# Two of six modulation parts: weights summed on VectorE, partitions added on TensorE

## The edit

For parts 2 and 3 VectorE multiplies each of the eight row tiles by the condition's column and adds it to a sum of 128 x 1024 (`ada_terms`), two tiles behind each of four units for part 2 and all eight behind the next unit for part 3. TensorE then adds over the partitions with a stationary operand of ones, four matmuls a part, ahead of the first scores (`ada_sums`). The two sums lie in the memory of the Toeplitz rows (`TOEP`), so the load of these waits for `ada_sums`; slabs of parts 2 and 3 are released by VectorE's last term. Part 3 has bank columns of its own. Parts 4 and 5 move from pairs 5 and 8 to pairs 4 and 7; VectorE reads parts 2 to 5 at pairs 0, 1, 4 and 7.

```diff
--- before.py
+++ after.py
@@ -148,9 +148,11 @@
         BIAS2 = area(0, 4, TT, T)
         GGF = area(2048, D)
         GGM = area(3072, D)
+        ADA_SUM = {2: area(0, D), 3: area(D, D)}
 
         SCORE_BANKS = ((0, 1), (5, 6))
         ADA_BANK = (6, 6, 7, 7, 7, 7)
+        ADA_COLUMN = (0, 0, 0, QC, 0, 0)
         TOEP = area(0, 8, T)
         QT = [area(4096, 4, T), area(6144, 4, T)]
         KTT = [area(5120, 4, T), area(7168, 4, T)]
@@ -418,7 +420,7 @@
 
         release = {}
         for n, g in enumerate(ADA):
-            release[g] = (sem("ada_rows_mm"), n + 1)
+            release[g] = (sem("ada_terms"), KT * (n - 1)) if n in ADA_SUM else (sem("ada_rows_mm"), n + 1)
         for p, (slab, *_) in enumerate(pieces):
             release[slab] = (sem("split_low"), p + 1)
         release[WFA] = release[WFA + 1] = (sem("branches_mm"), KT)
@@ -661,7 +663,7 @@
             pool.wait_ge(sem("trow_out"), 16)
             for half in CUM_PARTS:
                 pool.memset(half.bitcast(F32), 0.0).then_inc(sem("cum_zero"), 1)
-            pool.wait_ge(sem("forget_log"), 1)
+            pool.wait_ge(sem("ada_rows_mm"), 4)
             load(TOEP, bass.AP(tensor=toeplitz_dram.tensor, offset=toeplitz_dram.offset,
                                ap=[[1, P], [384, 8], [1, T]]), "toep_in")
 
@@ -1144,6 +1146,18 @@
                                  w[:, k, t * QC:(t + 1) * QC] if wide else mixed[:, k, :, t, :], start=k == 0, stop=k == KT - 1)
                 ins.then_inc(sem("ada_rows_mm"), 1)
 
+            def ada_sums(part):
+
+                pe.wait_ge(sem("ada_terms"), KT * (part - 1))
+                mixed = ADA_SUM[part].rearrange("p (j t i) -> p j t i", j=KT, t=QUARTERS)
+                for t in range(QUARTERS):
+                    dst = PS[CH * t:CH * (t + 1), ADA_BANK[part], ADA_COLUMN[part]:ADA_COLUMN[part] + QC]
+                    if part == 2:
+                        ins = mm(dst, ones[:, 0:CH], ADA_SUM[part][:, t * QC:(t + 1) * QC], start=True, stop=True)
+                    else:
+                        ins = mm(dst.rearrange("p (j i) -> p j i", j=KT), ones[:, 0:CH], mixed[:, :, t, :], start=True, stop=True)
+                ins.then_inc(sem("ada_rows_mm"), 1)
+
             pe.wait_ge(sem("vec_in"), 16 * 8)
             pe.wait_ge(sem("k_in"), 16)
             nc.tensor.transpose(PS[:, 7, 0:R_END], VROWS, ident[0:R_END, 0:R_END]).then_inc(sem("opening_mm"), 1)
@@ -1183,6 +1197,8 @@
             unit_products(FORGET_SUM, m1[0], (HTH1, HTL))
 
             pe.wait_ge(sem("att_ready"), 2)
+            for part in ADA_SUM:
+                ada_sums(part)
             pe.wait_ge(sem("unit_A"), m1[1])
             pe.wait_ge(sem("unit_D"), m1[2])
             pe.wait_ge(sem("mask_in"), 32)
@@ -1233,7 +1249,7 @@
                 ins.then_inc(sem("att_turned"), 1)
 
             pairs = NHEAD // 2
-            parts_at = {1: 2, 3: 3, 5: 4, 8: 5}
+            parts_at = {4: 4, 7: 5}
             for p in range(pairs + 1):
                 if p < pairs:
                     scores(p)
@@ -1604,6 +1620,20 @@
                 dve.wait_ge(sem("hid_high"), n + 1)
                 v.tensor_tensor(HL[:, n % FT, :], tile, HH[:, n % FT, :], ALU.subtract).then_inc(sem("hid_low"), 1)
 
+            def ada_terms(part, k0, k1):
+
+                done_before = KT * (part - 2)
+                if k0 == 0:
+                    slab_wait(dve, ADA[part])
+                w = slab_view(ADA[part])
+                for k in range(k0, k1):
+                    if k == 0:
+                        ins = v.tensor_scalar(ADA_SUM[part], w[:, k, :], COND[:, k:k + 1], None, ALU.mult)
+                    else:
+                        dve.wait_ge(sem("ada_terms"), done_before + k)
+                        ins = stt(ADA_SUM[part], w[:, k, :], COND[:, k:k + 1], ADA_SUM[part], ALU.mult, ALU.add)
+                    ins.then_inc(sem("ada_terms"), 1)
+
             def copy_units(u0, u1):
                 waiting = None
                 for u in units[u0:u1]:
@@ -1771,7 +1801,7 @@
                 dve.wait_ge(sem("ada_rows_mm"), part + 1)
                 dve.wait_ge(sem("gb_in"), 128 * (n + 1))
                 b, g = GB[n][:, 0, :], GB[n][:, 1, :]
-                link(v.tensor_tensor(b, PS[:, ADA_BANK[part], 0:QC], b, ALU.add))
+                link(v.tensor_tensor(b, PS[:, ADA_BANK[part], ADA_COLUMN[part]:ADA_COLUMN[part] + QC], b, ALU.add))
                 v.tensor_tensor(b, b, g, ALU.mult).then_inc(sem("ada_row"), 1)
 
             def ada_cols(part):
@@ -1780,7 +1810,7 @@
                 n = {0: 1, 1: 2, 3: 3, 4: 4}[part]
                 if n > 1:
                     dve.wait_ge(sem("ada_cols"), n - 1)
-                v.transpose(TURNED, PS[:, ADA_BANK[part], 0:QC]).then_inc(sem("ada_row"), 1)
+                v.transpose(TURNED, PS[:, ADA_BANK[part], ADA_COLUMN[part]:ADA_COLUMN[part] + QC]).then_inc(sem("ada_row"), 1)
                 dve.wait_ge(sem("ada_row"), part + 1)
                 bias = VC[:, R_ADA + 8 * part:R_ADA + 8 * part + 8]
                 dst = AB[:, 8 * (n - 1):8 * n]
@@ -1830,13 +1860,19 @@
             high, low = (half[0:8] for half in CUM_PARTS)
             link(v.tensor_scalar(high, PS[0:8, 7, 0:T], -1.0, None, ALU.mult))
             stt(low, PS[0:8, 7, 0:T], -1.0, high, ALU.mult, ALU.subtract).then_inc(sem("att_ready"), 1)
-            copy_units(FORGET_SUM, m1[0])
+            dve.wait_ge(sem("opening_D"), 3)
+            for u in range(FORGET_SUM, m1[0] - 2):
+                copy_units(u, u + 1)
+                ada_terms(2, 2 * (u - FORGET_SUM), 2 * (u - FORGET_SUM) + 2)
+            copy_units(m1[0] - 2, m1[0] - 1)
+            ada_terms(3, 0, KT)
+            copy_units(m1[0] - 1, m1[0])
 
             def mix_low(j):
                 dve.wait_ge(sem("mix_high"), j + 1)
                 v.tensor_tensor(HTH[:, j, :], PS[:, MIX_BANK[j], 0:T], MIXH[:, j, :], ALU.subtract).then_inc(sem("mix_low"), 1)
 
-            parts_at = {1: (ada_row, 2, 0), 3: (ada_cols, 3), 5: (ada_cols, 4), 8: (ada_row, 5, 1)}
+            parts_at = {0: (ada_row, 2, 0), 1: (ada_cols, 3), 4: (ada_cols, 4), 7: (ada_row, 5, 1)}
             split_at = {4: 0, 6: 2, 7: 3}
             for p in range(NHEAD // 2 + 1):
                 if p >= 1:
```

## The program it belongs to

```python
cond = jax.nn.silu(c)                               # (1, 1024)
mod = cond @ w_ada[l] + b_ada[l]                    # w_ada: 1024 x 6144
sh_m, sc_m, gt_m, sh_f, sc_f, gt_f = jnp.split(mod, 6, axis=-1)   # parts 0..5
h = rms_norm(x, g_pre_mix[l]) * (1 + sc_m) + sh_m   # parts 1, 0
proj = h @ w_in[l]                                  # q, k, v of 8 + 8 heads, forget gates
...                                                 # causal attention, forget bias / relative bias
x = x + gt_m * rms_norm(mix @ w_out[l], g_post_mix[l])            # part 2
h = rms_norm(x, g_pre_ffn[l]) * (1 + sc_f) + sh_f                 # parts 4, 3
y = moe_ffn(h, ...)                                 # 32 experts, top 4
x = x + gt_f * rms_norm(y, g_post_ffn[l])                         # part 5
...                                                 # second block: ffn, fourier + differential attention, ffn
```

## Baseline

| what | value |
|---|---|
| time, median of 3 runs | 1727.37 us (1722.57 to 1728.58) |
| the profiled execution's span | 1724.9 us |
| TensorE busy | 1482.1 us (86%) |
| VectorE busy | 740.2 us (43%) |
| ScalarE busy | 454.2 us (26%) |
| DMA over the span | 549.35 MB, mean 318 GB/s |
| modulation matmuls, all six parts (L1143) | 384 records, median 379 ns, first at 27.2 us, last at 163.9 us |

### Profiler output for the unedited kernel

The page is one execution under the profiler, slowest core; times in us unless marked ns, Lnnn a source line. Parts: engine busy times, 40 slices in busy tenths (PEclk is TensorE's granted clock), DMA queues, the critical chain, the costliest instruction groups (busy, mean ns, idle before and its releaser), DMA issues. The chain is left out here.

```text
span 1724.9 us, 26401 instructions
## 1 busy us (share of the span) xinstructions
PE 1482.1 (86%) x10287; PEld 853.4 (49%) x10287; DVE 740.2 (43%) x1420; ACT 454.2 (26%) x872; POOL 24.1 (1%) x48
## 2 busy tenths in 40 slices
PE   4999888887798999769977666759999999999998
PEld 3986622232232333213322111228888878888887
DVE  4736532423242232313322131337774546466764
ACT  2435310000010010000100000026553536265653
POOL 2002000000000000000000000000000000000000
PEclk9999999999899999899998888889999999999999
DMA  9849699999999999999999999972465731155460
GB/s 351 342 173 368 271 378 425 425 426 424 427 425 426 426 416 407 427 425 427 424 427 424 428 424 427 424 315 101 171 235 197 291 123 49 49 207 195 156 258 25
DMA packets 69014, 549.35 MB, mean 318 GB/s; under 512 B 6001, under 2 KB 6778, under 8 KB 44250
## 3 DMA queue, kind: packets, MB, share of 16 engines
q1 hardware_dynamic: 66392, 542.67, 76.6%
q0 software_dynamic: 1744, 3.53, 0.7%
q10 hardware_dynamic: 690, 0.48, 0.1%
HBM read 545.59 MB, written 1.07 MB: 317 GB/s over the span
## 5 line engine op out<-in xcount | busy, mean ns | idle before, releaser
L1326 PE MATMUL PS<-ring,arena 128*32 128x512 f32 x2768 | 345.3, 638 | 88.0 <-DMA ring<-in_w_gate_up 84.0
L1036 PE MATMUL PS<-ht_pair,weights_high 128*128 128x512 f32 x832 | 289.8, 392 | 3.0 <-DVE weights_low L1599 1.7
L1599 DVE TENSOR_TENSOR weights_low<-ring,weights_high 128x1024 fp32r<-128x1024 f32 x204 | 247.9, 1220 | 94.9 <-ACT weights_high L713 94.8
L1968 DVE TENSOR_SCALAR arena<-PS 128x256 f32<-128x256 f32 x47 | 19.9, 424 | 523.9 <-PE PS L1326 523.9
L1326 PEld LDWEIGHTS PS<-ring,arena 128*32 128x32 f32 x2768 | 86.0, 114 | 319.7 <-issue 185.7
L713 ACT ACTIVATE weights_high<-ring 128x1024 fp32r<-128x1024 f32 x204 | 214.3, 1057 | 88.8 <-PE PS L1032 88.7
L713 ACT ACTIVATE arena<-PS 128x256 f32<-128x256 f32 (+2 forms) x237 | 100.7, 432 | 514.9 <-PE PS L1383 345.2
L1038 PE MATMUL PS<-ht_pair,weights_low 128*128 128x256 f32 x832 | 232.8, 280 | 0.0
L1036 PEld LDWEIGHTS PS<-ht_pair,weights_high 128*128 128x128 f32 x832 | 155.7, 187 | 38.2 <-issue 4.0
L713 ACT ACTIVATE arena<-arena 128x256 f32<-128x256 f32 (+2 forms) x113 | 45.7, 405 | 452.0 <-DVE arena L1968 447.6
L1038 PEld LDWEIGHTS PS<-ht_pair,weights_low 128*128 128x128 f32 x832 | 157.2, 189 | 0.0
(11 more groups left out here) (275 smaller groups left out, 1587.0 us busy)
## 6 DMA issues: line engine op xcount, KB each, us to landing
ring<-in_w_gate_up SPq DMA_DIRECT2D x117, 2048.0 KB, 34.0
ring<-in_w_down SPq DMA_DIRECT2D x54, 2048.0 KB, 34.7
ring<-in_w_ada SPq DMA_DIRECT2D x6, 4096.0 KB, 17.0
ring<-in_w_in SPq DMA_DIRECT2D x6, 4096.0 KB, 13.0
arena<-in_w_gate_up SPq DMA_DIRECT2D x11, 2048.0 KB, 35.0
arena<-in_w_down SPq DMA_DIRECT2D x10, 2048.0 KB, 36.1
ring<-in_ffn_wg SPq DMA_DIRECT2D x4, 4096.0 KB, 13.9
ring<-in_ffn_wu SPq DMA_DIRECT2D x4, 4096.0 KB, 17.2
```

The source lines that it names most:

```text
L1036: mm(PS[:, bank, :].rearrange("p (a t) -> p a t", a=2), high, HT_PAIR[:, :, k, :], start=first, stop=False, skip_group_check=True)
L1326: ins = mm(PS[CH * t:CH * (t + 1), c % INL, :].rearrange("p (u n) -> p u n", u=2), XTE[b][c % INL][:, KT // 2 * half + k, :], w[:, k % 2, ...
L1599: v.tensor_tensor(low, w, high, ALU.subtract).then_inc(sem("split_low"), 1)
```

## Forecast, written ahead of the run

TensorE was taken to bound the stretch ahead of and in attention, the weight stream the experts. The terms -7.4 + 0.5 + 5.2 + 2 made +0.3 us, hence 1727 us, range 1721 to 1733.

## Measured

Run time stayed within half a per cent, up by 0.35%.

The changed kernel takes 1732.7 us (median of 8 runs, 1729.85 to 1735.19) beside 1726.53 us for the kernel before on the same chip. The ratio is 1.0035, 95% interval 1.0023 to 1.0048: 6 us slower, give or take 2. The profiled execution has a span of 1733.0 us, 8.1 us more than the one of the kernel before (1724.9); it was the slowest of the eight.

A forecast was written before the change was run, and what follows sets the result against it.

The forecast's parts named there:

- The sum: Whole kernel: -7.4 for removed matmuls, +0.5 partition sums, +5.2 delay, +2 clock, giving +0.3 us, which is nothing.
- The delay of the scores: Ahead of first scores: 19.3 us of VectorE passes, gaps take 8.6 and about 5.5, some 5.2 us delay the scores.
- The gain of the removed matmuls: Pair loop on TensorE: removing two modulation parts, 4.21 us each, gives about 3.2 and 4.2, together 7.4 us.
- The failed step: Pair 1: transposes at 126.34 could not begin before VectorE's normalization ended at 123.05, so removal gives only about 3.2 us.
- The clock: Start of attention: TensorE idles about 6 us instead of about one, and the lower granted clock loses 1 to 3 us more.
- The last pair: End of attention: the prediction has no term for parts 4 and 5 moving to pairs 4 and 7.
- The named way to slower: Fifth pair: scores wait some 8 us for Toeplitz rows loaded only behind the sums, giving 1737 us; slower 0.10.
- a microsecond lost in attention moves the end by about one: Attention to kernel end: TensorE is busiest, the experts behind live on the weight stream, so attention's microseconds carry through about one-to-one.

The follow-up runs named there:

- the first filler: 19 spare matmuls between the two partition sums, ahead of the first scores, added to the changed kernel: 1729.13 us, ratio 1.0025 to the kernel before.

## Afterwards

### Why the prediction was wrong

The prediction was no change (1727 us, 1721 to 1733); the kernel became 6 us slower, ratio 1.0035. The main cause: the change opened idle stretches on TensorE, ahead of the scores and ahead of the last two pairs' final matmuls, and they cost more in waiting and in granted clock than the removed matmuls gave back. In the two profiled executions the output projection behind attention starts 7.4 us later (173.0 against 165.7 us). That splits into three terms: +4.9 us until the first scores, -0.7 us over the loop of pairs, +3.2 us behind the last scores. The loop's -0.7 is a gain of 4.0 us by the removed matmuls and a loss of 3.3 us by the clock. The sum had said 5.7 for the delay with the partition sums, -7.4 for the matmuls, 2 for the clock and nothing for the last pair. So two of its steps failed, the worth of the removed matmuls (3.4 us too high) and the missing last pair (3.2 us).

- **The delay of the scores was sized right.** It said VectorE's 19.3 us of terms would fill 14 us of idle time and delay the scores by 5.2 us, and the partition sums would take another 0.5. They came 4.9 us later in all, TensorE idling 4.5 us until VectorE's last term. With part 2 alone on VectorE the scores started at 114.1 us, on time: all of this delay is part 3's eight terms (10 us in one block) in front of the last copy.
- **The gain of the removed matmuls was too large: 7.4 us said, about 4 there at full clock.** Two executions with the clock at 1.00 through the loop of pairs show it: with both parts off TensorE, but 2.9 us of spare matmuls put in pair 1, the loop took 37.5 us; with parts 2 and 3 on TensorE it took 41.5 us. The failed step is part 2, said to give 3.2 us: it filled the wait for the first softmax. The prediction read that wait's end from a trace in which the clock stood at 0.50 there; at full clock the first transposes began 9.0 us behind the first scores with part 2 and 8.4 us without it, so it gave 0.6 us. (Part 3 was said to give nearly 4.2 us; its matmuls took 3.66.) With part 2 alone moved TensorE idled 2.96 us in its place, the clock fell, and the projection began only 0.7 us earlier than before.
- **The clock was named, and its cost came out at the upper end: 1 to 3 us said, 2 to 3.3 measured.** In the changed kernel it was at the lower of its two levels (0.50) for about 20 us. The loop over pairs took 43.8 us (42.6 with parts 4 and 5 moved back), and 37.5 us with both idle stretches filled as well: 5 to 6 us, against the 3 us that a shorter drop cost the kernel before. Filling only the stretch ahead of the scores just moved the drop to the next one, and brought the projection 2.3 us forward. Filling that one as well raised the clock from 0.57 to 1.00 in 126 to 138 us, brought the projection another 3.9 us forward and took the time, as a ratio to the kernel before, from 1.0024 to 0.9986 (1728.0 to 1724.3 us).
- **The last pair was missed.** The sum had no term for parts 4 and 5 moving to pairs 4 and 7. Part 5, between the transposes of pair 6 and its products, had filled the wait for ScalarE's copy of these transposes, which comes only behind the exponentials of the last pair. Now part 5 stands ahead of both; TensorE idles 2.05 us there and does the products of pair 6 and the transposes of pair 7 at half clock, so that the section takes 10.0 us instead of 6.8. Putting both parts back gave 3.8 us by the times (ratio 1.0013 instead of 1.0035, give or take 3 us). The same move in the kernel before cost 2.8 us (1.0016, interval 1.0002 to 1.003).
- **The named way to slower did not happen.** The Toeplitz rows landed 11.7 us after their issue at 119.6 us, and the scores that need them, at 143.6 us, did not wait.

The Trainium skill, page "TensorE: Matmul & The Clock Gate", part 1, says that "the default state is throttled, and activity releases the throttle", between 1.2 and 2.4 GHz. The two levels 0.50 and 1.00 agree. The release by activity is not what these rows show: in the changed kernel TensorE was busy for all 6 us of 120 to 126 and of 132 to 138, at 0.50. The measurement decides.

Behind attention the two profiled executions agree. The first matmul of the experts starts at 222.8 instead of 214.4 us, 8.4 us later; from there to the last of them it is 926.0 and 925.8 us, and from there to the end 584.2 and 584.7 us. So the 8.1 us between the two spans arose ahead of the experts, 7.4 of them ahead of the output projection. This bears out that a microsecond lost in attention moves the end by about one, in this pair of executions.

What stays open: over all the kernels the totals follow attention only within a few us, because the stretches behind it vary from execution to execution. Between the projection and the experts it was 46.9 us in the two executions in which the clock stayed at 1.00 (parts 4 and 5 moved back; part 2 alone moved), and 48.5 to 49.8 in the six in which it fell; the experts took 921.1 to 926.0 us and what follows 584.2 to 590.0. With part 2 alone moved the median was 1727.9 us (ratio 1.0016) although the profiled execution was ahead of the kernel before at every mark. With the first filler and parts 4 and 5 moved back, the projection was 1.7 us later than before and the time 4 us longer (1.0024). Times of one kernel spread over some 10 us, whether the clock falls at the start of attention differs between executions, and why was not settled. So the terms above are shown in the traces, and the 6 us between the medians are only in keeping with their sum of 7.4.

### What to carry to other kernels

Matmuls that stand in a wait cost next to nothing (0.6 us for the 64 of part 2) and may be worth their time in clock: before taking work off TensorE, ask what it would do in its place, and take first what stands between work that doesn't wait. When such work moves between pairs of a pipeline, price the place it leaves at the pipeline's end, where no next pair's scores fill the wait. Work for VectorE should end before the copy that the next stage needs; eight terms in one block ahead of it cost 4.9 us, eight terms two by two beside the units cost nothing.

### What the runs showed of the hardware

Behind 4.5 us of idling the granted clock stayed at 0.50 for about 20 us of nearly unbroken attention matmuls (scores, transposes and products with 64 to 128 rows). In the kernel before it fell at about 117 us, after 0.94 us of idling that had ended at 114.31 us, and was at 1.00 again soon after the 64 matmul records of part 2 had begun at 122.20 us. The same opening, with the same 0.94 us, kept 1.00 throughout in another execution. A stretch of 2.96 us (three executions) and one of 2.05 us (three executions) were each time followed by 0.50; filled with spare matmuls, or with part 5, neither was. A VectorE pass over 128 x 1024 took 1.28 us with two tensor inputs (1.32 from one to the next in a chain of seven) and 0.73 to 0.75 us with one.
